# Recurrent gates of rounds 2 and 3 computed as split products, in a Griffin plus MoBA two-layer trunk

### Which function is being tuned?

```python
def recurrent_mixer(h, w_in, conv_w, conv_b, w_r, b_r, w_i, b_i, lam, w_out):
    proj = h @ w_in                                   # 1024 -> 2048
    xb, gate = proj[..., :1024], proj[..., 1024:]
    xb = causal_depthwise_conv(xb, conv_w, conv_b)    # width 4
    y = rg_lru(xb, w_r, b_r, w_i, b_i, lam)
    return (y * silu(gate)) @ w_out

def rg_lru(x, w_r, b_r, w_i, b_i, lam):
    r = sigmoid(block_diag_linear(x, w_r, b_r))       # 4 blocks of 256 x 256
    i = sigmoid(block_diag_linear(x, w_i, b_i))
    log_a = 8 * r * log_sigmoid(lam)
    a = exp(log_a)
    u = sqrt(max(1 - exp(2 * log_a), 0)) * (i * x)
    return associative_scan(_linear_scan_op, (a, u), axis=1)

def reference(x, ...):
    x = x + recurrent_mixer(rms_norm(x, rg_norm), ...)
    x = x + attention_mixer(rms_norm(x, at_norm), ...)
    return rms_norm(x, final_norm)
```

### What was edited?

The gate weights of rounds 2 and 3 become one chunk R of the ring, between X3 and G1; it is split like the others. The convolution output of these rounds is split too: ScalarE copies it to `yhi` (`xc_high`), VectorE subtracts to `ylo` (`xc_low`), and the gates of the two rounds are taken as three fp32r products. Gates of rounds 0 and 1 stay as they were. On TensorE round 3's gates move behind G2. On ScalarE the high part of G2 moves from ahead of `conv_start(2)` to behind `decays(1)`, that is ahead of `root(0)`, and the high part of G3 from behind `decays(2)` to ahead of it. On VectorE the low part of G1 moves behind `input_gate(1)` and that of G2 behind `branch(3)`, ahead of `scan(0)`.

```diff
@@ -31,7 +31,7 @@
 
 
 
-CHUNKS = ("X0 X1 G0 X2 X3 G1 G2 G3 O0 O1 O2 O3 "
+CHUNKS = ("X0 X1 G0 X2 X3 R G1 G2 G3 O0 O1 O2 O3 "
           "Q0 K0 V0 S0 Q1 K1 V1 S1 Q2 P0 K2 V2 S2 Q3 K3 V3 S3 P1 P2 P3").split()
 N = {name: n for n, name in enumerate(CHUNKS)}
 NRAW, NSPLIT = 4, 5
@@ -159,6 +159,7 @@
 
         xn_rdy, xc_init, tap_step = sems("xn_rdy xc_init tap_step")
         i_done, r_done, ti_rdy, tr_rdy, a_rdy, a2_rdy = sems("i_done r_done ti_rdy tr_rdy a_rdy a2_rdy")
+        xc_hi, xc_lo = sems("xc_hi xc_lo")
         a2c_rdy, m_rdy, ix_rdy, u_rdy, scan_rdy = sems("a2c_rdy m_rdy ix_rdy u_rdy scan_rdy")
         gn_rdy, tg_rdy, sg_rdy, y_rdy = sems("gn_rdy tg_rdy sg_rdy y_rdy")
         yhi_rdy, ylo_rdy, out_done, x1_rdy = sems("yhi_rdy ylo_rdy out_done x1_rdy")
@@ -206,9 +207,7 @@
 
             def load_gates(r):
 
-                if r > 1:
-                    sp.wait_ge(r_done, r - 1)
-                sp.dma_start(rr[:, r % 2 * GCHUNK:(r % 2 + 1) * GCHUNK], w_r[r]).then_inc(r_in[r % 2], 16)
+                sp.dma_start(rr[:, r * GCHUNK:(r + 1) * GCHUNK], w_r[r]).then_inc(r_in[r], 16)
 
             for c, (a, b) in enumerate(FIRST):
                 at, words = slice(a * T, b * T), (b - a) * T
@@ -220,13 +219,10 @@
             load_gates(0)
             load(3)
             load_gates(1)
-            for n in range(4, N["G2"] + 1):
+            for n in range(4, N["G3"] + 1):
                 load(n)
-            load_gates(2)
-            load(N["G3"])
             sp.dma_start(tab[:, P:], tables[:, P:]).then_inc(t_in, 16)
             load(N["O0"])
-            load_gates(3)
             for n in range(N["O1"], N["S1"]):
                 load(n)
 
@@ -376,16 +372,30 @@
                 last.then_inc(used[slot(n)], 1)
 
             def gates(r, i_bank, r_bank):
-                pe.wait_ge(r_in[r % 2], 16 * (r // 2 + 1))
-                pe.wait_ge(tap_step, 6 * (r + 1))
+
+                n = N["R"]
+                if r < 2:
+                    pe.wait_ge(r_in[r], 16)
+                    pe.wait_ge(tap_step, 6 * (r + 1))
+                else:
+                    piece_ready(n, 0)
+                    pe.wait_ge(xc_hi, r - 1)
+                    pe.wait_ge(xc_lo, r - 1)
                 for g, bank, done in ((1, i_bank, i_done), (0, r_bank, r_done)):
                     for m in range(HT):
                         for k in range(HT):
-                            c = r % 2 * GCHUNK + k * 2 * CW + g * CW + m * P
-                            x_ = slice(r % 2 * RW + k * T, r % 2 * RW + (k + 1) * T)
-                            last = mm(bank[:, m * T:(m + 1) * T], rr[:, c:c + P], xc[:, x_], m == 0 and k == 0,
-                                      k == HT - 1)
-                    last.then_inc(done, 1)
+                            at = r % 2 * GCHUNK + k * 2 * CW + g * CW + m * P
+                            c = slice(at, at + P)
+                            o = bank[:, m * T:(m + 1) * T]
+                            if r < 2:
+                                x_ = slice(r * RW + k * T, r * RW + (k + 1) * T)
+                                last = mm(o, rr[:, c], xc[:, x_], m == 0 and k == 0, k == HT - 1)
+                            else:
+                                x_ = slice(r * RW + k * T, r * RW + (k + 1) * T)
+                                last = split3(o, whi[slot(n)][:, c], wlo[slot(n)][:, c], yhi[:, x_], ylo[:, x_],
+                                              m == 0 and k == 0, k == HT - 1)
+
+                    last.then_inc(used[slot(n)] if r == NR - 1 and g == 0 else done, 1)
 
             def sum_squares(layer, bank):
                 pe.wait_ge(sum_step, 3 * layer)
@@ -415,10 +425,10 @@
             pe.wait_ge(tr_rdy, 1)
             gates(2, A[0], A[1])
             project("G1", W[3])
+            pe.wait_ge(gn_rdy, 1)
+            project("G2", W[2])
             pe.wait_ge(xn_rdy, 4)
             gates(3, W[0], W[1])
-            pe.wait_ge(gn_rdy, 1)
-            project("G2", W[2])
             pe.wait_ge(gn_rdy, 2)
             project("G3", W[3])
             pe.wait_ge(ti_rdy, 3)
@@ -592,6 +602,11 @@
                     nc.scalar.activation(xc[:, s], xn[:, s], ACT.Identity, bias=con[:, c:c + 1],
                                          scale=con[:, c - 1:c]).then_inc(xc_init, 1)
 
+            def xc_high(r):
+
+                act.wait_ge(tap_step, 6 * (r + 1))
+                nc.scalar.activation(yhi[:, r * RW:(r + 1) * RW], rnd(xc, r), ACT.Copy).then_inc(xc_hi, 1)
+
             def gate_tanh(i):
                 act.wait_ge(gn_rdy, i + 1)
                 if i:
@@ -605,7 +620,10 @@
             def gate_sigmoids(r, i_bank, r_bank):
 
                 for g, t, bank, done, rdy in ((1, ti, i_bank, i_done, ti_rdy), (0, tr, r_bank, r_done, tr_rdy)):
-                    act.wait_ge(done, r + 1)
+                    if r == NR - 1 and g == 0:
+                        act.wait_ge(used[slot(N["R"])], turns(N["R"]))
+                    else:
+                        act.wait_ge(done, r + 1)
                     if r:
                         act.wait_ge(*((ix_rdy, r) if g else (a_rdy, HT * r)))
                     for m in range(HT):
@@ -670,16 +688,19 @@
             act.wait_ge(c4_rdy, 2)
             decays(0)
             gate_tanh(0)
+            split_hi("R")
             split_hi("G1")
-            split_hi("G2")
             conv_start(2)
             gate_sigmoids(1, A[2], A[3])
+            xc_high(2)
             decays(1)
+            split_hi("G2")
             root(0, ACT.Exp)
             conv_start(3)
             gate_sigmoids(2, A[0], A[1])
+            xc_high(3)
+            split_hi("G3")
             decays(2)
-            split_hi("G3")
             gate_tanh(1)
             split_hi("O0")
             gate_sigmoids(3, W[0], W[1])
@@ -861,6 +882,11 @@
                         stt(xc[:, at + i:at + T], xn[:, at:at + T - i], con[:, c:c + 1], xc[:, at + i:at + T],
                             ALU.mult, ALU.add).then_inc(tap_step, 1)
 
+            def xc_low(r):
+                dve.wait_ge(xc_hi, r - 1)
+                tt(ylo[:, r * RW:(r + 1) * RW], rnd(xc, r), f(yhi)[:, r * RW:(r + 1) * RW], ALU.subtract)\
+                    .then_inc(xc_lo, 1)
+
             def gate(i, name, bank):
                 n = N[name]
                 dve.wait_ge(used[slot(n)], turns(n))
@@ -926,15 +952,18 @@
             split_lo("X3")
             input_gate(0)
             silu(0)
-            split_lo("G1")
+            split_lo("R")
             branch(2, W[0])
             conv(2)
             input_gate(1)
+            xc_low(2)
+            split_lo("G1")
+            branch(3, W[1])
             split_lo("G2")
-            branch(3, W[1])
             scan(0)
             conv(3)
             input_gate(2)
+            xc_low(3)
             gate(1, "G1", W[3])
             split_lo("G3")
             silu(1)
@@ -1093,7 +1122,8 @@
     ri = ri.reshape(NR, HT, P, 2 * CW).transpose(0, 2, 1, 3).reshape(NR, P, GCHUNK)
     of = {"X": w_in[:NR], "G": w_in[NR:], "O": out1, "Q": w_at[:NR], "K": w_at[NR:2 * NR],
           "V": w_at[2 * NR:3 * NR], "S": w_at[3 * NR:], "P": out2}
-    weights = np.stack([of[n[0]][int(n[1])] for n in CHUNKS])
+    r23 = np.concatenate([ri[2], ri[3]], 1)
+    weights = np.stack([r23 if n == "R" else of[n[0]][int(n[1])] for n in CHUNKS])
     per_channel = np.stack([*np.asarray(rg_conv_w)[0], np.asarray(rg_conv_b)[0], np.asarray(rg_b_rgate)[0].reshape(D),
                             np.asarray(rg_b_igate)[0].reshape(D), np.asarray(rg_lambda)[0]])
 
@@ -1114,7 +1144,7 @@
     arrays = {
         "first": np.concatenate(first),
         "w": weights,
-        "w_r": ri,
+        "w_r": ri[:2],
         "consts": np.concatenate([
             per_channel.reshape(NCONST, KT, P).transpose(2, 1, 0).reshape(P, KT * NCONST),
             np.stack([np.asarray(rg_norm)[0], np.asarray(at_norm)[0], np.asarray(final_norm)])
```

### Where does the old version spend its time?

The page is one execution under the profiler, slowest core; times in us unless marked ns, Lnnn a source line. Parts: engine busy times, 40 slices in busy tenths (PEclk is TensorE's granted clock), DMA queues, the critical chain, the costliest instruction groups (busy, mean ns, idle before and its releaser), DMA issues.

```text
span 220.8 us, 3972 instructions
## 1 busy us (share of the span) xinstructions
PE 213.6 (97%) x1596; PEld 202.9 (92%) x1596; DVE 168.2 (76%) x230; ACT 140.0 (63%) x218; POOL 14.3 (6%) x38
## 2 busy tenths in 40 slices
PE   7999999999999999999999999999999999999990
PEld 3899999999999999999999999988999999998880
DVE  2897996989978999899777998869426879548433
ACT  5893997999895985715496907833028570185353
POOL 4587000000000000000000000000000000000000
PEclk9999999999999999999999999999999999999997
DMA  6999877740654299303499366480900640000005
GB/s 172 383 406 422 350 278 284 275 178 3 202 194 177 76 355 355 168 3 83 103 338 377 150 236 238 178 304 0 371 12 0 202 181 0 3 0 0 3 0 190
DMA packets 9505, 40.01 MB, mean 181 GB/s; under 512 B 1296, under 2 KB 2960, under 8 KB 5776
## 3 DMA queue, kind: packets, MB, share of 16 engines
q1 hardware_dynamic: 9200, 39.46, 48.7%
q10 hardware_dynamic: 288, 0.31, 0.4%
HBM read 37.66 MB, written 1.05 MB: 175 GB/s over the span
## 4 chain that ended last, share of the span: by engine, by line
PE 86%; DVE 8%; ACT 2%; issue 2%; POOL 0%; DVEq 0%; ACTq 0%; POOLq 0%
PE work L302 60%; PE acc L302 25%; DVE wlo L811 3%; DVE rot L979 1%; PE work L461 1%; ACT whi L552 1%; ACT xn L733 0%; ACT xn L725 0%; DVE xt L1069 0%; DVE tr L981 0%; DVE ti L981 0%; DVE hh L1005 0%; DVE work L990 0%; DVE ti L983 0%; DVE tr L983 0%
## 5 line engine op out<-in xcount | busy, mean ns | idle before, releaser
L302 PE MATMUL work<-hhi,whi 128*128 128x256 f32 x304 | 87.6, 288 | 0.0
L302 PE MATMUL work<-hlo,whi 128*128 128x256 f32 x304 | 84.9, 279 | 0.0
L302 PE MATMUL work<-hhi,wlo 128*128 128x256 f32 x304 | 84.9, 279 | 0.0
L811 DVE TENSOR_TENSOR wlo<-raw,whi 128x2048 fp32r<-128x2048 f32 (+2 forms) x35 | 70.9, 2043 | 6.5 <-ACT whi L552 5.8
L552 ACT ACTIVATE whi<-raw 128x2048 fp32r<-128x2048 f32 (+2 forms) x35 | 59.2, 1712 | 1.0 <-DMA raw<-w 0.8
L302 PEld LDWEIGHTS work<-hhi,wlo 128*128 128x128 f32 x304 | 57.6, 189 | 0.0
L302 PEld LDWEIGHTS work<-hhi,whi 128*128 128x128 f32 x304 | 57.2, 188 | 0.3
L302 PEld LDWEIGHTS work<-hlo,whi 128*128 128x128 f32 x304 | 57.2, 188 | 0.3
L715 ACT ACTIVATE ix<-work,rtok 128x256 f32<-128x256 f32 x8 | 3.4, 472 | 30.9 <-PE work L302 30.9
L302 PE MATMUL acc<-yhi,whi 128*128 128x256 f32 x64 | 18.0, 281 | 0.0
L302 PE MATMUL acc<-ylo,whi 128*128 128x256 f32 x64 | 18.0, 281 | 0.0
(11 more groups left out here) (116 smaller groups left out, 331.7 us busy)
## 6 DMA issues: line engine op xcount, KB each, us to landing
raw<-w SPq DMA_DIRECT2D x29, 1024.0 KB, 5.4
rr<-w_r SPq DMA_DIRECT2D x4, 512.0 KB, 5.5
raw<-first SPq DMA_DIRECT2D x7, 256.0 KB, 5.1
raw<-w SPq DMA_DIRECT2D x2, 512.0 KB, 6.5
xt<-sq SPq DMA_DIRECT2D x16, 64.0 KB, 2.0
xt<-first SPq DMA_DIRECT2D x3, 256.0 KB, 4.1
out_t<-xt SPq DMA_DIRECT2D x3, 256.0 KB, 2.3
sq<-g_last SPq DMA_DIRECT2D x1, 512.0 KB, 9.2
```

Of the source, the lines that this page charges most:

```text
L302: return pe.matmul(o, w_, x_, start=start, stop=stop, skip_group_check=True)
L811: tt(wlo[s][:, piece(n, c)], raw[n % NRAW][:, piece(n, c)], f(whi[s])[:, piece(n, c)], ALU.subtract)\
```

### How fast was the old version?

| What | Value |
|---|---|
| Time, median of 3 runs | 222.98 us (222.4 to 224.34) |
| Profiled execution: its own time, its span | 222.63 us, 220.8 us |
| TensorE busy with matmuls | 213.6 us, 97% of the span |
| VectorE, ScalarE busy | 168.2 us (76%), 140.0 us (63%) |
| Chain that ended last, by engine | PE 86%, DVE 8%, ACT 2%, issue 2% |
| Splits: high parts (ScalarE), low parts (VectorE), 35 of each | 59.2 us, 70.9 us |
| Copy to `yhi`, 128x512 for the most part, mean | 773 ns |
| Granted TensorE clock, 0 to 215 us | 1.00 in every stretch looked at |
| Granted TensorE clock, 215 to 220 us, where PE is busy 0.54 us of 5 | 0.78 |

### What did the forecast say?

The prediction took TensorE to bound layer 0. It added 4.6 us on the path (5.8 idle less 1.24 saved) and 1.2 us for slow matmuls to 222.98, giving 228.8 us, range 225.0 to 231.5.

### Faster or slower?

Slower: a run takes 2.6% more time than it did.

The changed kernel takes 228.55 us (median of 6 runs, 227.62 to 230.29), the kernel before 222.85 us in the same runs. The ratio is 1.0259, with a 95% interval of 1.0228 to 1.029: slower by 5.7 us. The profiled execution took 228.73 us, its span is 226.6 us against 220.8.

The account below looks back on a forecast made before the run.

Parts of the forecast that it names:

- the main mechanism: End of layer 0: added splits, copies and waits on ScalarE and VectorE delay O3's low part, so TensorE idles 5.8 us.
- The shorter gates save 1.24 us of TensorE.: Gates of two rounds: 24 fp32r products in 2.83 us replace 16 fp32 passes in 3.45 us, saving 1.24 us.
- The queues of ScalarE and VectorE come 5.4 us later.: Layer 0: added work 1.8 + 1.3, new waits 0.7 + 2.2, less 0.6 of old waiting, about 5.4 us.
- The two new waits of ScalarE: ScalarE's copies for rounds 2 and 3 wait for their convolutions: 0.7 us and 2.2 us.
- TensorE idles 5.8 us ahead of O2 and O3, 4.6 us on the path.: O3's low part comes at 83.2 us, TensorE asks at 77.4: 5.8 us idle, less 1.24 saved, 4.6 us.
- The lower clock costs 1.2 us.: TensorE's clock may drop in the gap at layer 0's end; slow matmuls after it add 1.2 us.
- Layer 1 gives nothing back.: Layer 1 starts later by the 4.6 us and has no slack to give back.
- The way to the other side: Splits start earlier than placed, the two queues' new waits stay under TensorE's work, only shorter gates are left: 221.7 us.

### Why the kernel became slower, and what the prediction had right and wrong

The main cause: y and the splits of the last two output rounds (O2 and O3) come about 5.2 us later, because ScalarE's queue is later by that much, and TensorE, which has nothing else to do there, idles 4.3 us ahead of O2 and 0.8 us ahead of O3. Before, it had only 0.4 us to spare at O3, so O3's first matmul comes 5.0 us later (83.40 us instead of 78.43). A second loss comes out of the first: the granted clock falls to 0.50, the lower of its two levels, as the gap ends, and from O3's first matmul to layer 1 it takes 12.6 us instead of 10.6, for 21 steps from matmul to matmul are of 0.213 us instead of 0.118. Layer 1 then gives 1.2 us back. Together 5.0 + 2.0 - 1.2 = 5.8 us, the difference of the two spans.

Point by point:

- The forecast was 228.8 us, with 225.0 to 231.5 as the range. The measured 228.55 us lies in it, and the direction and the main mechanism came true. That the number is so close is luck: the forecast added up 4.6 us of delay, 1.2 us for the clock and nothing for layer 1, where the traces show 5.0, 2.0 and -1.2 us.
- *The shorter gates save 1.24 us of TensorE.* The two rounds' 24 fp32r products each take 2.83 us (from 42.85 to 45.68 us for round 2) in place of 3.45. The first output round starts only 0.63 us earlier: the changed kernel's profiled execution began layer 0's rounds 0.3 us late, and the step to the first matmul of that round is 0.44 us instead of 0.12, with 0.16 us of it idle.
- *The queues of ScalarE and VectorE come 5.4 us later.* The copy of y of rounds 0 and 1 moved from 57.31 to 62.55 us, 5.2 us. The two new waits of ScalarE, for the convolutions of rounds 2 and 3 ahead of the added copies, were forecast as 0.7 and 2.2 us and are 0.68 and 2.15 us; scan 0 starts 3.3 us later, where 3.1 was said. That this queue binds is shown by experiment: with the split of G3 moved into the 2.15 us wait, and nothing else changed, TensorE's wait for y fell from 4.3 to 2.5 us and the kernel took 227.13 us. With round 3's gates put back ahead of G2 in the changed kernel, ScalarE kept its times within 0.1 us, TensorE idled 4.5 us ahead of the gates instead, and the kernel took 227.2 us, so the place of the gates didn't make the queue late.
- *TensorE idles 5.8 us ahead of O2 and O3, 4.6 us on the path.* It idles 4.3 + 0.8 = 5.1 us there, with slow matmuls between the two waits, and O3 starts 5.0 us later than before. The forecast took O3's low part to be ready 0.7 us ahead of need; the trace of the kernel before has 0.4 us (78.02 against 78.43 us).
- *The lower clock costs 1.2 us.* This term was mis-sized. The profile has the clock at 0.86 from 80 to 82 us, 0.50 from 82 to 88 us, and the cost is 2.0 us by the trace. With the gap filled by matmuls of zeros the clock stayed at 1.00, the way from O3's first matmul to layer 1 took 10.7 us instead of 12.6, and the time was 227.07 us; the interval of that run (1.0112 to 1.0232) touches that of the changed kernel (1.0228 to 1.029), so the size is read from the trace rather than from the time.
- *Layer 1 gives nothing back.* This step failed. Layer 1 took 125.3 us against 126.5 us before, 1.2 us less, with the same work. Its matmuls follow each other at 0.1133 us for long stretches in which they took 0.1178 us before. In the kernel with the gap filled, layer 1 took 126.5 us again, and its matmuls 0.1178 us. What sets this pace stays open.
- *What the prediction left out: the place of round 3's gates.* Moving only these gates behind G2, in the kernel before, without any split product, made 228.65 us, as slow as the whole change: ScalarE then waits 4.83 us for them and copies y at 62.37 us. In the changed kernel this limit is hidden just under that of the queue: with the splits of G2 and G3 both moved early, ScalarE waited 0.79 us for the gates and the time was 226.92 us, no better than with G3's alone. So putting back one of the two new orders, that of ScalarE's splits or that of the gates on TensorE, gives back only 1.3 to 1.6 us of the 5.7. Moving G2's split ahead of the square root costs 1.2 us by itself (224.15 us against 222.98 in the kernel before).

The way to the other side that the prediction named, the new waits staying under TensorE's work, didn't come about: TensorE had only 0.4 us to spare ahead of O3 and 1.9 us ahead of `ylo`, the low part of y, before the change.

The Trainium skill, page "TensorE: Matmul & The Clock Gate", section "Architectural detail: the array is 16× 32×32, not 1× 128×128", says that ScalarE and VectorE work strictly first in, first out, while TensorE can pull weight loads ahead of running matmuls. By that rule a wait in ScalarE's queue holds back ready work behind it, and the traces agree: ScalarE sat idle 2.15 us while G3's chunk was there, since with its split written ahead of the copy it ran at once, at 52.53 us.

Left open: a kernel with split products in which round 3's gates and the queue are both repaired was not tried, so whether the 1.2 us of shorter gates can be kept at all isn't known. Round 3's gates as split products have to wait for a convolution that ends at 54.5 us, while TensorE would be ready for them, ahead of G2, at 51.3 us.

### What carries over to other kernels?

When TensorE is 97% busy, work taken off it is worth only what the other engines' queues can follow: read how much earlier than needed each split and each y is ready (here 0.4 us ahead of O3), and add the waits that each new step brings into a queue worked strictly in order. A new copy that waits for another engine costs the wait too; put ready work ahead of it. And price a gap of TensorE at more than its length: here 4.3 + 0.8 us of idle time cost 2.0 us more in slow matmuls. The shortest gap of these kernels behind which the clock fell was 2.4 us, with 0.6 us more soon after it; behind a gap of 1.3 us alone it stayed at 1.00.

### What did the runs show of the hardware?

TensorE's fp32r matmuls (128x256) had two paces at a granted clock of 1.00, with the same form: 0.1178 us and 0.1133 us from one to the next. In the kernel before they went at 0.1178 us from 28 to about 108 us. In the changed kernel they changed to 0.1133 us behind 0.16 us of idle time at 65.6 us, and had that pace again once the clock was back after the gap ahead of O2. Idle time is not the rule, though. In the kernel with the gap filled the same 0.16 us at 66.4 us and the 1.3 us ahead of O3 left the pace at 0.1178 us; the kernel before changed to 0.1133 us at 109 us behind a few plain fp32 matmuls, with no idle time; and the changed kernel was back at 0.1178 us from 127 to 140 us. TensorE's timeline of the kernel with G2's split late shows one such change, from one matmul to the next, at the first matmul of O3:

```profile
80.48 0.28 PE L302 MATMUL acc<-ylo,whi 128*128 128x256 f32 x1
80.60 0.28 PE L302 MATMUL acc<-yhi,wlo 128*128 128x256 f32 x1
80.72 0.35 PE L302 MATMUL acc<-yhi,whi 128*128 128x256 f32 x1
80.91 0.28 PE L302 MATMUL acc<-ylo,whi 128*128 128x256 f32 x1
81.02 0.28 PE L302 MATMUL acc<-yhi,wlo 128*128 128x256 f32 x1
```

Up to the first matmul of O3, at 80.72 us, the step is 0.12 us, then once 0.19 us, and from there 0.11 us, on to about 95 us. Layer 1 took 126.5 us in the two kernels that entered it at 0.1178 us (the kernel before and the one with the gap filled), and 125.2 to 125.9 us in the six that entered it at 0.1133 us, by one trace of each. What the two paces are, and what switches them, was not settled.

The Trainium skill, page "TensorE: Matmul & The Clock Gate", section "Wait — 56ns, not 53.3ns?", gives the step from matmul to matmul as N ÷ 1.2 GHz at the low clock and N ÷ 2.4 GHz plus about 2.5 ns at the high one. For 256 columns that is an estimate of 0.2133 us and 0.1092 us. The traces agree on the first (0.213 us at a clock of 0.50) and not on the second: both paces seen here at 1.00, 0.1133 and 0.1178 us, are longer.
